# Mixture-of-experts decoder step: a tail's products in one up block and one down block, and raw weights given back on VectorE's signal

## The diff under test

All tail up products stand in one block ahead of grain 7, which waits for the `lo` of grain 11; all tail down products stand in one block behind the fourth down grain. A raw chunk counts as free when VectorE has written the `lo` of its last grain and the item's whole up (or down) block of the tail has been issued and done; in an item without a tail TensorE gives the second signal at once.

```diff
-    TAILED = {6: (0, 1, 2), 11: (3, 4, 5, 6, 7)}
-    FREED = [max(ORDER.index((kt, 1)), *(q for q, kts in TAILED.items() if kt in kts)) + 1 for kt in range(KT)]
+    TAILED = 7
...
             def wait_freed(i, c):
-                if c < KT:
-                    wait_used(sp, i, FREED[c] - 1)
-                else:
-                    wait_used(sp, i, GU + 2 * (c - KT) + 1)
+                last = ORDER.index((c, 1)) if c < KT else GU + 2 * (c - KT) + 1
+                sp.wait_ge(s["lo"], i * GRAINS + last + 1)
+                sp.wait_ge(s["gt_mm" if c < KT else "yt_mm"], i + 1)
...
-            def down_tail(i, first, T):
-                for c in range(2):
-                    pe.wait_ge(s[f"raw{KT + first // 2 + c}"], i * 16 + 16)
-                for k in range(4):
-                    last = tail_down(first + k, T)
-                return last
+            def down_tail(i, T):
+                pe.wait_ge(s["aT_t"], i + 1)
+                for c in range(DN):
+                    pe.wait_ge(s[f"raw{KT + c}"], i * 16 + 16)
+                for kt in range(KT):
+                    last = tail_down(kt, T)
+                last.then_inc(s["yt_mm"], 1)
...
                 for q in range(HEAD, GU):
-                    if tail and q in TAILED:
-                        pe.wait_ge(s["lo"], i * GRAINS + q + 1)
-                    if tail and q == min(TAILED):
+                    if tail and q == TAILED:
+                        pe.wait_ge(s["lo"], i * GRAINS + ORDER.index((KT - 1, 0)) + 1)
                         pe.wait_ge(s["xt"], i + 1)
...
                         tail_bias(tail)
-                    if tail:
-                        for k in TAILED.get(q, ()):
+                        for k in range(KT):
                             last = tail_up(k, tail)
-                        if q == GU - 5:
-                            last.then_inc(s["gt_mm"], 1)
+                        last.then_inc(s["gt_mm"], 1)
                     up_grain(i, q)
...
-                    if tail and kt == 0:
-                        pe.wait_ge(s["aT_t"], i + 1)
-                        down_tail(i, 0, tail)
                     down_grain(i, kt)
                 pe.wait_ge(s["aT"], i * 2 + 2)
                 if tail:
-                    down_tail(i, FOOT, tail).then_inc(s["yt_mm"], 1)
+                    down_tail(i, tail)
```

## The computation

```python
def moe(h, w_router, b_router, w_gu, b_gu, w_down, b_down):   # D_MODEL = D_FF = 1024, float32
    ...                                                      # top 4 of 32, softmax, sort by expert
    gu = lax.ragged_dot(xs, w_gu, group_sizes) + b_gu[e_sorted]
    gate = jnp.minimum(gu[:, :D_FF], SWIGLU_LIMIT)
    up = jnp.clip(gu[:, D_FF:], -SWIGLU_LIMIT, SWIGLU_LIMIT)
    act = gate * jax.nn.sigmoid(SWIGLU_ALPHA * gate) * (up + 1.0)
    out = lax.ragged_dot(act.astype(w_down.dtype), w_down, group_sizes) + b_down[e_sorted]
    out = out * probs.reshape(-1)[order][:, None].astype(out.dtype)
    return jax.ops.segment_sum(out, tok_sorted, num_segments=n).reshape(shp)
```

## Where the time went without the edit

| what | value |
|---|---|
| median of three runs | 2194.89 us (2194.12 to 2195.54) |
| profiled execution, span | 2192.6 us |
| TensorE busy | 2059.1 us, 94% |
| VectorE busy | 1621.2 us, 74% |
| ScalarE busy | 1279.9 us, 58% |
| read from and written to HBM | 572 MB, mean 261 GB/s |
| one VectorE split of a grain | 1.22 us |
| one ScalarE split of a grain | 1.05 us |
| one grain on TensorE, start to start (1452.02 to 1453.38 us of the timeline) | 1.36 us |

### Its profile

How to read it: one execution, slowest core, us unless ns; L and a number is a source line. 1 busy time by engine, 2 the same in 40 slices (tenths; PEclk the granted TensorE clock), 3 DMA queues, 4 the chain that set the end, 5 groups by cost and what they waited for, 6 DMA issues and landing times.

```text
span 2192.6 us, 38702 instructions
## 1 busy us (share of the span) xinstructions
PE 2059.1 (94%) x11946; PEld 1503.0 (69%) x11947; DVE 1621.2 (74%) x2213; ACT 1279.9 (58%) x1717; POOL 784.6 (36%) x997
## 2 busy tenths in 40 slices
PE   6998999999958999999999999999999999999995
PEld 4996766666647676676666677767676676777552
DVE  4533456666668687787777689988897798899667
ACT  3632443334316676676765568767776676877544
POOL 3224345555623233223331323433232233334124
PEclk7999999999969999999999999999999999999997
DMA  9767511211268787898887789999898898999665
GB/s 343 232 222 267 170 49 51 68 49 54 87 229 330 264 316 281 293 351 289 278 310 255 260 294 375 364 341 331 290 370 324 287 339 333 345 359 390 243 226 180
DMA packets 154530, 572.25 MB, mean 261 GB/s; under 512 B 22560, under 2 KB 41773, under 8 KB 120165
## 3 DMA queue, kind: packets, MB, share of 16 engines
q1 hardware_dynamic: 127405, 511.87, 62.1%
q0 software_dynamic: 25520, 56.53, 10.6%
q10 hardware_dynamic: 1552, 3.13, 0.4%
HBM read 521.36 MB, written 50.29 MB: 261 GB/s over the span
## 4 chain that ended last, share of the span: by engine, by line
PE 53%; DVE 6%; issue 6%; ACT 4%; DVEq 1%; DMA 0%; ACTq 0%; POOLq 0%
PE pg L2235 9%; PE pg L2236 9%; PE pg L2238 9%; PE py L2194 6%; PE py L2170 4%; PE py L2171 4%; PE py L2174 4%; PE pg L2208 3%; DVE lo L2459 3%; ACT hi L2371 2%; PE pt L2165 1%; PE pg L2228 1%; DVE pair L2477 1%; DVE pair L2473 1%; ACT sigm L2379 1%
## 5 line engine op out<-in xcount | busy, mean ns | idle before, releaser
L2235 PE MATMUL pg<-hi,xs 128*128 128x512 f32 x1056 | 429.4, 407 | 0.0
L2236 PE MATMUL pg<-lo,xs 128*128 128x512 f32 x1056 | 411.8, 390 | 0.0
L2459 DVE TENSOR_TENSOR lo<-spare,hi 128x1024 fp32r<-128x1024 f32 x264 | 306.3, 1221 | 85.2 <-ACT hi L2371 82.2
L2459 DVE TENSOR_TENSOR lo<-w_out,hi 128x1024 fp32r<-128x1024 f32 x272 | 312.4, 1220 | 59.2 <-ACT hi L2371 59.1
L2238 PE MATMUL pg<-hi,xs 128*128 128x512 f32 x1056 | 325.5, 389 | 0.0
L2459 DVE TENSOR_TENSOR lo<-raw,hi 128x1024 fp32r<-128x1024 f32 x264 | 314.1, 1220 | 7.1
L2371 ACT ACTIVATE hi<-spare 128x1024 fp32r<-128x1024 f32 x264 | 260.2, 1050 | 43.7 <-PE pg L2238 43.7
L2371 ACT ACTIVATE hi<-raw 128x1024 fp32r<-128x1024 f32 x264 | 271.0, 1053 | 25.1 <-PE pg L2238 24.2
L2371 ACT ACTIVATE hi<-w_out 128x1024 fp32r<-128x1024 f32 x272 | 265.5, 1050 | 32.4 <-SPq L2002 28.0
L2235 PEld LDWEIGHTS pg<-hi,xs 128*128 128x128 f32 x1056 | 198.3, 188 | 72.7 <-DVE lo L2459 13.3
L2170 PE MATMUL py<-hi,aT 128*128 128x512 f32 x528 | 218.8, 414 | 12.1 <-ACT aT L2383 5.5
(11 more groups left out here) (487 smaller groups left out, 3646.2 us busy)
## 6 DMA issues: line engine op xcount, KB each, us to landing
w_out<-in_w_gu SPq DMA_DIRECT2D x136, 1024.0 KB, 6.9
spare<-in_w_gu SPq DMA_DIRECT2D x132, 1024.0 KB, 10.3
raw<-in_w_down SPq DMA_DIRECT2D x132, 1024.0 KB
ada_w<-in_w_ada SPq DMA_DIRECT2D x4, 2048.0 KB
spare<-in_w_ada SPq DMA_DIRECT2D x4, 2048.0 KB
moe_rows<-small SPq DMA_DIRECT2D x9, 512.0 KB, 6.7
w_v<-in_w_in SPq DMA_DIRECT2D x2, 2048.0 KB, 17.4
w_i<-in_w_in SPq DMA_DIRECT2D x2, 2048.0 KB, 18.6
```

Of the source, the lines that this page charges most:

```text
L2235: pe.matmul(pg[u][b][:, :], xs[:, kt, 0, :], wh[:, u, :], start=False, stop=False)
L2236: pe.matmul(pg[u][b][:, :], xs[:, kt, 0, :], wl[:, u, :], start=False, stop=False)
L2459: dve.tensor_tensor(lo[q % RING][:, :, :], grain(q % GRAINS), hi[q % RING][:, :, :].bitcast(F32), ALU.subtract).then_inc(s["lo"], 1)
```

## Forecast, written ahead of the run

TensorE was taken as the bound in the experts' stage. Waits of 1.9, 0.5 and 1.5 us, less savings of 0.3, 0.3 and 0.6 us, were put near 2.6 us an item, times 16: 42 us, so about 2236 us, between 2211 and 2251.

## Timing with the edit

The kernel now needs 2.3% more time.

The changed kernel takes 2245.57 us (2243.43 to 2248.98, four runs) against 2195.12 us of before on the same chip: ratio 1.0228, 95% interval 1.0214 to 1.0243, so 50.5 us slower.

A forecast was written before the change was run, and what follows sets the result against it.

The forecast's parts named there:

- three waits of TensorE: Per item: about 1.9 us ahead of the up block, 0.5 us after the up grains, 1.5 us at VectorE's second SwiGLU.
- what the change gives back: Savings per item: about 0.3 us each in up and in down, and the 0.6 us wait for the tail's columns.
- TensorE is the bound and nobody waits for chunks, so giving them back earlier is worth nothing: Experts' stage: TensorE's grains follow every 1.36 us, no ScalarE split waits for a raw chunk; earlier transfers gain nothing.
- TensorE waits 1.9 us ahead of grain 7: Up block: grain 11 ready near 1450.8, TensorE through grain 6 at 1448.9, so it waits about 1.9 us.
- VectorE runs dry in the long block and the tail's SwiGLU comes late, 0.5 us more: End of up: grain 18's split ends near 1466.0, then the tail's SwiGLU; TensorE, done near 1470.4, waits 0.5 us more.
- TensorE meets VectorE's second SwiGLU, another 1.5 us: Down part: 2.0 us of products moved behind, VectorE later by 3 us; they meet near 1477, another 1.5 us of waits.
- Against this stand 0.3 us for one block's entry and exit saved in up and in down each, and the 0.6 us wait for the tail's columns: Savings per item: one entry and exit in up and in down, about 0.3 us each, plus the 0.6 us columns wait.
- 16 items of the same loss: Experts' stage: net loss near 2.6 us an item, times 16 items, 42 us.
- The rival, that the loads are tighter than the waits show and an earlier start helps, to 2188 us: Loads: earlier start brings steadier flow and the lo wait proves short, about 2188 us; faster by over 0.2%: chance 0.06.

## Looking back

### Why the prediction was right, and which term was mis-sized

The change made the kernel 50.5 us slower (2195.1 to 2245.6 us, ratio 1.0228). The main cause is the place of the tail's one up block, ahead of grain 7, where it waits for a split, and where its length keeps VectorE's later work back. With the same joined block ahead of grain 11 and all else as in the changed kernel, 2187.5 us were measured. Of these 58 us, 27 went when most of the wait for the split was removed, and with it the spells of half clock in 64-row items (2218.3 us); the other 31 stand behind the block. The forecast was 2236 us in a range of 2211 to 2251, from three waits of TensorE. They held in kind and, where the tail has 32 rows, in size; what the change gives back was put too high, and the 64-row tails were not sized.

**TensorE is the bound and nobody waits for chunks, so giving them back earlier is worth nothing: right that it is worth nothing, wrong that it is always earlier.** The kernel before with only the new signals took 2192.2 us, ratio 0.9995 (0.9985 to 1.0005). In its trace the first load of an item without a tail moved from 10.5 to 2.7 us behind the item's first up product, but in an item with a 32-row tail from 14.5 to 24.4 us, because the new signal waits for the whole block of the tail. That this cost nothing either bears the premise out: nobody waits for chunks. The trace-analysis page of the Trainium skill ("Perfetto Trace Analysis", section Optimization Strategy) advises to look for the gaps on the engine that bounds and for the semaphore that each is waiting on. The waits measured here agree: those of the DMA queue were long before the change (1013 us in 262 times, 800 to 2100 us) and their new signals changed no time, those of TensorE were short (1.93 us at the block) and decided it.

**TensorE waits 1.9 us ahead of grain 7, as the `lo` of grain 11, the low part that VectorE writes, is late: right.** It waited 30.9 us in 16 items, 1.93 us each. The lateness is ScalarE's, which begins the split of grain 8 only after it has copied the tail's rows. With this copy moved behind ScalarE's split of grain 11, the waits fell from 29.0 to 4.6 us (800 to 2190 us), and the kernel took 2218.3 us. The block's products read the raw chunks and not the `lo`; no run let the block wait for the last raw chunk alone.

**VectorE runs dry in the long block and the tail's SwiGLU comes late, 0.5 us more: right for 32 rows, too small for 64.** VectorE idled 6.72 us, and the stretch to the first transpose of the activations grew by 0.63 us with 32 rows and by 1.65 us with 64, whose SwiGLU is wider. With the tail's SwiGLU ahead of the splits of grains 16 to 18 the growth went with 32 rows (back to 1.36 us) and was halved with 64 (3.01 to 2.12 us).

**TensorE meets VectorE's second SwiGLU, another 1.5 us: right in size.** The stretch from the first down grain to the second transpose grew from 2.88 to 4.39 us. It has two causes. 0.7 us come from the down products moved away: with the down block alone joined the stretch was 3.59 us. The other 0.8 us come only with the early up block, and TensorE spends them waiting for VectorE's second SwiGLU; with the tail's SwiGLU put ahead of three splits 0.7 us of them stayed (4.28 us), so no run took them away without moving the block.

**Against this stand 0.3 us for one block's entry and exit saved in up and in down each, and the 0.6 us wait for the tail's columns: this is the term that was mis-sized.** The entry and exit in up gave 0.37 us (29.68 to 29.31 us with the block ahead of grain 11). The joined down block gave only 0.50 us and not 0.9: the stretch to the first down grain fell by 2.31 us (3.73 to 1.42), and the last stretch rose by 1.81. The wait of 0.6 us in part gave way to one for ScalarE's copy of the 128 tokens' activations: the first down product now stands 1.42 us behind the first transpose, and 1.36 us in an item without a tail, which has two transposes fewer and waits 0.3 us there. So 0.87 us came back and not 1.2, and an item with a 32-row tail lost 3.24 us (1.93 + 0.63 + 1.51 - 0.87 = 3.20), not 2.6. The forecast's own terms, 1.9 + 0.5 + 1.5 less 1.2, make 2.7 and not 2.6, which would be 43 us over 16 items and not 42.

**16 items of the same loss: wrong for the four with a 64-row tail.** In the trace eleven items with a 32-row tail lost 3.2 us each (35.5 us together) and the first such item 1.1 us. Two with a 64-row tail lost 4.2 us each and two 5.9 us each, 20 us together; each of the second pair had 3.4 us at half of TensorE's clock, which is the 1.7 us between the pairs. Three items without a tail became 1.15 us shorter each. The sum is 53 us, as is the difference of the spans.

**The rival, that the loads are tighter than the waits show and an earlier start helps, to 2188 us:** it did not happen. That the kernel with the block ahead of grain 11 took 2187.5 us is no sign of it: with two up blocks in place of that one, and all else the same, 2194.1 us were measured, so 6.6 us come from joining them there (0.37 us in 16 items is 5.9 us). The new giving back has a small part: in its traces three items are 1.15 us shorter, 3.4 us together, which the times alone do not tell from zero.

The costs do not simply add up. The up block alone ahead of grain 7 brings 2235.0 us (+41), the joined down block alone 2194.1 us (+0), both 2245.6 us (+50.5). The first down block, as before, hid VectorE's lateness; to move it away is nearly free only while VectorE is in time.

### What to carry to other kernels

Before a block of products is moved forward on the engine that bounds, look up when the last operand that it waits for is ready, on the engine that makes it, and what that engine waits for itself: here 1.9 us late, 16 times. Then ask what the producers can do during the block: with a ring of eight grains a block of 7 us ahead of grain 7 let VectorE split only up to grain 14 and left it idle for 6.7 us, while ahead of grain 11 it could split up to grain 18, all that it had to do before the block's result, and the block cost nothing. A block of other work on TensorE can be the cover that hides a chain of VectorE, so two moves that cost 0 and 41 us alone cost 50 us together.

### What the runs showed of the hardware

Short waits can cost more than their length. In the changed kernel TensorE was idle for 2.07 to 2.08 us ahead of the block in the four 64-row items. In two of them the granted clock then fell within the block from its full level (2.4 GHz) to half (1.2 GHz) for 3.4 us. In the one shown it fell 1.3 us into the block; the block's first half took 8.76 us, the second 7.06:

```profile
1150.23 0.62 PE L2185 MATMUL py<-bgu,sel 128*64 128x512 bf16 x4 [2.08 <-DVE lo L2452]
1150.66 8.76 PE L2192 MATMUL py<-w_out,xs_t 128*64 128x512 f32 x32
1159.22 7.06 PE L2192 MATMUL py<-spare,xs_t 128*64 128x512 f32 x32
```

The windows of the same kernel (TensorE's granted clock is the number 0.81 and 1.00 behind POOL's):

```profile
1150.20:1159.20 9.00, 8.97 (x36) 3.51 (x38) 3.29 (x3) 0.90 (x1) 3.90 (x8) 0.81 0.10 29
1159.20:1166.00 6.80, 6.80 (x34) 2.52 (x30) 0.00 (x0) 0.00 (x0) 2.31 (x5) 1.00 0.02 1
```

The same wait in another 64-row item of the same run was followed by a block at full clock (7.06 us for each half). In the kernel with the up block alone joined, all four fell, and with the tail's SwiGLU put earlier three. The 32-row items, with 1.9 us of wait, never did in the traces of the changed kernel. With the block still ahead of grain 7 but ScalarE's copy moved behind split 11, the idle time ahead of it was 0, 1.62, 0 and 0.19 us, and no 64-row item fell; with the block ahead of grain 11 none did either. So the fall goes with the wait, but the same wait does not always bring it. "TensorE: Matmul & The Clock Gate" of the Trainium skill (section What's actually happening) says that a gate passes full or half clock according to how busy TensorE has recently been; the two levels in these rows agree with it.

Left open: why VectorE began the split of grain 8 some 1.1 us later behind ScalarE's rounding in items 6, 18 and 24 of the kernel before than elsewhere, and in none of the seven kernels with the new giving back. Each is the first item of a group of six of the outer loop, has no tail and follows an item with one; items 12 and 30 also come first in a group and were not longer. No run was made on it; it is 3.4 us of the spans in all.
